# A hybrid decoder layer: the router's token tiles and the low part of b1 made by VectorE alone

**Trace summary.** One profiled execution on the slowest core, in us unless ns is written; L12 is line 12 of the kernel. 1 busy time (PEld: TensorE's weight loads), 2 busy tenths in 40 slices (PEclk: granted clock), 3 DMA queues, 4 the chain that ended last, 5 costly groups with the idle time before them and its releaser, 6 DMA issues.

```text
span 1539.0 us, 21289 instructions
## 1 busy us (share of the span) xinstructions
PE 1450.6 (94%) x7112; PEld 1182.1 (77%) x7112; DVE 1314.7 (85%) x1370; ACT 989.1 (64%) x906; POOL 174.9 (11%) x100
## 2 busy tenths in 40 slices
PE   6998979699999999999999999999999999999991
PEld 4796769578888877888888888888877888888870
DVE  6543863779999999999999999999999999999991
ACT  4232662367777777777777777777777777777761
POOL 0000110301111111111111111111111111111101
PEclk9998989699999999999999999999999999999995
DMA  7732023589999999999999999999999999999924
GB/s 269 217 115 98 1 57 109 192 302 357 365 363 368 364 366 367 365 363 371 366 369 374 365 366 368 356 366 365 367 358 367 365 365 363 366 369 364 369 89 139
DMA packets 74146, 468.82 MB, mean 305 GB/s; under 512 B 9141, under 2 KB 11606, under 8 KB 22966
## 3 DMA queue, kind: packets, MB, share of 16 engines
q1 hardware_dynamic: 64886, 434.71, 74.6%
q0 software_dynamic: 9216, 33.56, 8.5%
HBM read 443.08 MB, written 25.16 MB: 304 GB/s over the span
## 4 chain that ended last, share of the span: by engine, by line
PE 87%; DVE 4%; DMA 4%; ACT 2%; issue 1%; POOL 0%; SPq 0%; POOLq 0%; ACTq 0%; DVEq 0%
PE psum L930 24%; PE psum L931 23%; PE psum L936 23%; PE psum L945 3%; DMA band_dram<-band_rows 2%; PE psum L967 2%; PE psum L1591 2%; PE psum L975 2%; PE psum L1592 2%; PE psum L1593 2%; PE psum L956 2%; PE psum L1612 1%; PE psum L1614 1%; PE psum L1613 1%; DMA fin<-acc_dram 0%
## 5 line engine op out<-in xcount | busy, mean ns | idle before, releaser
L554 DVE TENSOR_TENSOR w_lo<-ring,w_hi 128x2048 fp32r<-128x2048 f32 x384 | 872.7, 2288 | 51.7 <-ACT w_hi L545 48.4
L545 ACT ACTIVATE w_hi<-ring 128x2048 fp32r<-128x2048 f32 x384 | 735.5, 1916 | 167.4 <-PE psum L936 152.7
L930 PE MATMUL psum<-w_hi,xe_hi 128*128 128x512 f32 x1024 | 416.7, 407 | 1.7 <-issue 1.2
L931 PE MATMUL psum<-w_hi,xe_lo 128*128 128x512 f32 x1024 | 401.8, 392 | 0.0
L936 PE MATMUL psum<-w_lo,xe_hi 128*128 128x512 f32 x1024 | 274.8, 390 | 0.2 <-DVE w_lo L554 0.2
L930 PEld LDWEIGHTS psum<-w_hi,xe_hi 128*128 128x128 f32 x1024 | 193.1, 189 | 61.3 <-issue 24.7
L936 PEld LDWEIGHTS psum<-w_lo,xe_hi 128*128 128x128 f32 x1024 | 192.3, 188 | 41.5 <-DVE w_lo L554 0.6
L931 PEld LDWEIGHTS psum<-w_hi,xe_lo 128*128 128x128 f32 x1024 | 193.5, 189 | 36.0
L930 PE MATMUL psum<-w_hi,hid_hi 128*128 128x512 f32 x512 | 205.9, 402 | 1.4 <-DVE hid_lo L820 1.4
L931 PE MATMUL psum<-w_hi,hid_lo 128*128 128x512 f32 x512 | 200.3, 391 | 0.0
L632 POOL DMA_INDIRECT xe<-u_dram,slot_token x32 | 74.0, 2312 | 611.0 <-DVE slot_row L792 591.6
(11 more groups left out here) (238 smaller groups left out, 1556.3 us busy)
## 6 DMA issues: line engine op xcount, KB each, us to landing
ring<-stream SPq DMA_DIRECT2D x399, 1024.0 KB, 7.4
acc_dram<-h SPq DMA_DIRECT2D x5, 512.0 KB, 5.0
h<-x SPq DMA_DIRECT2D x1, 2048.0 KB, 10.3
u_dram<-u SPq DMA_DIRECT2D x4, 512.0 KB, 2.7
fin<-acc_dram SPq DMA_DIRECT2D x4, 512.0 KB, 6.9
y<-fin SPq DMA_DIRECT2D x4, 512.0 KB, 2.6
band_dram<-band_rows SPq DMA_DIRECT2D x1, 1532.0 KB
bias<-band_dram SPq DMA_DIRECT2D x1, 1024.0 KB, 5.7
```

The source lines that it names most:

```text
L545: nc.scalar.activation(w_hi[parts][:, :], ring[ringslot][:, :], ACT.Copy).then_inc(hi_done, 1)
L554: nc.vector.tensor_tensor(w_lo[parts][:, :], ring[ringslot][:, :], w_hi[parts][:, :].bitcast(F32), ALU.subtract).then_inc(lo_done, 1)
L930: MM(outs[n], xh[:, k0 + i, :], wh[:, i, cols], start=(first and i == 0), stop=False)
L931: MM(outs[n], xl[:, k0 + i, :], wh[:, i, cols], start=False, stop=False)
```

**Starting point.**

| | before |
|---|---|
| time, median of 3 runs | 1541.84 us (1541.46 to 1542.44) |
| span of the profiled execution | 1539.0 us |
| TensorE busy | 1450.6 us (94%) |
| VectorE busy | 1314.7 us (85%) |
| ScalarE busy | 989.1 us (64%) |
| GpSimd busy | 174.9 us (11%) |
| chain that ended last, by engine | PE 87%, DVE 4%, DMA 4%, ACT 2% |

**Computes.**

```python
u = rmsnorm(h, norm_ffn_g)                    # (512, 1024)
logits = u @ w_router + b_router              # 32 experts
top_val, top_idx = lax.top_k(logits, 4)
gate = softmax(top_val)
# tokens are sorted by expert, padded per expert to blocks of 128 rows
def expert_block(xb, e):
    hid = clamped_swiglu(xb @ w1[e] + b1[e])  # 1024 -> 2048 -> 1024
    return hid @ w2[e] + b2[e]                # 1024 -> 1024
h = h + segment_sum(expert_block(...) * gate)
y = rmsnorm(h, norm_final_g)
```

**Change tried.** VectorE makes all four tiles of u2. ScalarE no longer scales tiles 2 and 3, and turns tile 3 right after tile 2. GpSimd's two multiplications are gone, and so is its subtraction for the low part of b1, which VectorE makes after it has added the b2 terms to tiles 2 and 3 of h. The stores of u2 wait for VectorE's semaphore for all four tiles.

```diff
@@ -311,7 +311,7 @@
             sem, ("vec_loaded", "band_ps", "band_made", "pads_made", "ss_ps", "rstd_made",
                   "rstd_t_ps", "rstd_tok_made"))
         dt_row_made, dt_t_ps, mask_rounded = map(sem, ("dt_row_made", "dt_t_ps", "mask_rounded"))
-        wr_scaled, u_scaled, u_late = map(sem, ("wr_scaled", "u_scaled", "u_late"))
+        wr_scaled = sem("wr_scaled")
         sq_summed, trash_stored, incl_loaded = map(sem, ("sq_summed", "trash_stored", "incl_loaded"))
         b2_hi_done, b2_lo_done, gates_made, gates_hi_made = map(
             sem, ("b2_hi_done", "b2_lo_done", "gates_made", "gates_hi_made"))
@@ -395,11 +395,7 @@
             act.wait_ge(h_made, 2 * N_OUT)
             squares(1, slice(768, D))
             turned(2)
-            act.wait_ge(h_rms, 1)
-            for t in (2, 3):
-                A_(u2[t][:, :], h[:, t, :], ACT.Copy, scale=rms2[:, t:t + 1]).then_inc(u_scaled, 1)
-                if t == 2:
-                    turned(3)
+            turned(3)
             act.wait_ge(b1_loaded, 32)
             A_(b1_hl[:, :], b1_raw[:, :], ACT.Copy).then_inc(b1_hi_done, 1)
             act.wait_ge(top_made, 1)
@@ -417,7 +413,7 @@
             step(V.tensor_tensor(rms2[:, :], ssq2[:, 0:TT], ssq2[:, TT:2 * TT], ALU.add))
             V.tensor_scalar(rms2[:, :], rms2[:, :], 1.0 / D, EPS, ALU.mult, ALU.add).then_inc(h_mean, 1)
             dve.wait_ge(h_rms, 1)
-            for t in range(2):
+            for t in range(TT):
                 V.scalar_tensor_tensor(u2[t][:, :], h[:, t, :], rms2[:, t:t + 1], ffn_g[:, :],
                                        ALU.mult, ALU.mult).then_inc(u_made, 1)
 
@@ -610,18 +606,6 @@
             pool.wait_ge(h_mean, 1)
             G.tensor_tensor(rms2[:, :], rms2[:, :], power[:, 0:TT], ALU.pow).then_inc(h_rms, 1)
 
-            for t in (2, 3):
-                if t == 2:
-                    pool.wait_ge(h_rms, 1)
-                else:
-                    pool.wait_ge(u_late, 1)
-                pool.wait_ge(u_scaled, t - 1)
-                G.tensor_tensor(u2[t][:, :], u2[t][:, :], ffn_g[:, :], ALU.mult).then_inc(u_late, 1)
-            pool.wait_ge(u_late, 2)
-            pool.wait_ge(b1_hi_done, 1)
-            G.tensor_tensor(b1_hl[E:2 * E, :], b1_raw[E:2 * E, :], b1_hl[E:2 * E, :].bitcast(F32),
-                            ALU.subtract).then_inc(b1_lo_done, 1)
-            pool.wait_ge(b1_lo_done, 1)
 
 
 
@@ -863,6 +847,11 @@
                     dst = h[:, t, :].rearrange("p (n c) -> p n c", n=2)
                     V.tensor_tensor(dst, dst, psum[:, b:b + 2, :], ALU.add).then_inc(acc_made, 1)
 
+            def bias_low():
+                dve.wait_ge(b1_hi_done, 1)
+                V.tensor_tensor(b1_hl[E:2 * E, :], b1_raw[E:2 * E, :], f(b1_hl[E:2 * E, :]),
+                                ALU.subtract).then_inc(b1_lo_done, 1)
+
             def a_pass(base, first):
                 for e in range(2):
                     slot_masks(e, base + e)
@@ -875,10 +864,13 @@
                     slot_scalars(e, base + e)
                 if first:
                     constants(2)
+                    bias_low()
                 select(0, 0)
                 for j in range(EARLY * first, 4):
                     c = LEAD + j
                     if j == max(2, EARLY * first):
+                        if first:
+                            dve.wait_ge(b1_lo_done, 1)
                         x_part(base, 0, 0)
                         x_part(base, 0, 1, HT)
                     low_of(dve, EXPERT_SLOT[j], base * PER_EXPERT + (c + 1), c % SPLITS)
@@ -1129,10 +1121,7 @@
             sp.dma_start(b1_raw[E:2 * E, :], b1[:, :]).then_inc(b1_loaded, 16)
             second_load(sp, EARLY - 1)
             for t in range(TT):
-                if t < 2:
-                    sp.wait_ge(u_made, t + 1)
-                else:
-                    sp.wait_ge(u_late, t - 1)
+                sp.wait_ge(u_made, t + 1)
                 sp.dma_start(u_dram[t * P:(t + 1) * P, :], u2[t][:, :]).then_inc(u_stored[t // 2], 16)
             moe_sync(sp)
 
```

**Forecast.** Bound: a single chain from last logits to gather and first expert, mostly VectorE's work, not TensorE throughput. Terms: -5.6 + 0.2 + 0.2 = -5.2 us, giving 1536.6 us, range 1534.2 to 1539.4 us.

**After the run.** Run time stayed within half a per cent, down by 0.31%.

| | before | after |
|---|---|---|
| time, median of 5 runs | 1541.84 us (1540.39 to 1542.45) | 1536.09 us (1535.25 to 1537.86) |
| ratio after / before | | 0.9969, 95% interval 0.9958 to 0.9980 |
| span of the profiled execution | 1539.0 us | 1536.0 us |

The kernel is 0.31% faster by that ratio; the medians themselves differ by 5.75 us (0.37%), inside the interval.

The account below looks back on a forecast made before the run.

Parts of the forecast that it names:

- What was to come back: Router, VectorE: logits addition (2.19 us) and 16-column subtraction (3.91 us), held by GpSimd, fall to about 0.3 and 0.2: 5.6 us back.
- The two further token tiles: Router, VectorE before the logits: two more products, 2.48 us, fill its idle 2.27 us; 0.2 us shows.
- ScalarE turning the last tile 1.3 us sooner: Router: the logits are ready before VectorE's products end at about 283.95, so VectorE sets the pace for the first time.
- The low part of b1 on VectorE: Before the first xe_lo: costs VectorE about 2.4 us where it idled 2.21 us; 0.2 us shows.
- The stores of the token tiles: The gather's other condition, all token tiles stored, is met earlier than before; no size given.
- the expert loop: After the first gather: begins 5.2 us sooner, runs on behind the chain without waiting for transfers, otherwise unchanged.
- The case against: The two VectorE instructions are slow for another reason: nothing comes back, about 1543 us; no chance of its own given.
- the two additions: VectorE's added work, two more token-tile products and b1's low part: 0.2 us each, or up to 1.5 us if nothing returns.

**Why the prediction was right.**

**The main cause.** Two VectorE instructions on the chain from logits to gather, each with both inputs in SBUF, were held until the GpSimd instruction running beside them, which reads SBUF (the on-chip buffer with the kernel's tiles) as well, had ended. With GpSimd's work gone they fell from 2.19 to 0.29 us and from 3.91 to 0.17 us, 5.64 us in sum, and the first gather is issued 5.61 us sooner. Putting two useless GpSimd instructions that read SBUF beside them, with all else as in the changed kernel, brought back 2.33 and 3.91 us and the old time (1.0003 of the kernel before, 0.9991 to 1.0015). With two GpSimd memsets there instead, which read nothing, they stayed at 0.29 and 0.17 us. The Trainium skill, "SBUF — State Buffer", section "Who interferes with whom", states that a VectorE instruction with two SBUF inputs contends with a GpSimd instruction that reads SBUF and not with one that only writes it, since its second input comes through a read interface that both share, and that the shared ports are an exclusive lock. The traces agree: 2.33 us beside GpSimd's reading instruction of 2.34 us, 0.29 us beside a memset.

**The time.** The forecast was 1536.6 us in 1534.2 to 1539.4; measured were 1536.09 us, and 1536.77 us when the same kernel was measured again. The forecast gain of 5.2 us stands against ratios of 0.9969 and 0.9966, 4.8 and 5.2 us of 1541, and against medians that differ by 5.75 and 4.52 us. Agreement to a few tenths of a microsecond is luck; the range and the direction are not.

**What was to come back** was put at 1.9 + 3.7 us, and came at 1.90 + 3.74 us. The evidence was there before the change: VectorE's odd durations ended 0.14 and 0.04 us after GpSimd's instructions, while a neighbour of the same shape took 0.29 us. That neighbour has an input in PSUM (the matmul results' buffer) and began just before GpSimd's second product, so it gave the undisturbed length; that two SBUF inputs are needed for the hold it couldn't show.

**The two further token tiles** were to fill VectorE's idle 2.27 us and show with 0.2 us. They filled it: VectorE's tiles end at 283.99, 4.87 us after they start, and the logits multiplication starts 4.80 us after the first tile, against 4.75 us before. They show with 0.05 us; the 0.2 us was too high.

**ScalarE turning the last tile 1.3 us sooner** was right: it starts 0.21 us ahead of VectorE's first token tile, where it started 1.05 us after it. It brings nothing that shows by itself: with it in place and GpSimd busy the time is the old one. It only let VectorE's tiles set the pace.

**The low part of b1 on VectorE** was to cost 0.2 us of its 2.4. It takes 2.28 us; with it cut to one column the kernel took 0.9970 of the time before against 0.9966 with it, and the profiles show 0.26 us when the gather lands early. When the gather lands late VectorE waits again after it. Whether it ever helps to make the gather late was not settled.

**The stores of the token tiles**, which the gather waits for as well, were to be done earlier than before: the last is issued at 284.0 us, where it was issued at 286.1.

**What the prediction did not have.** It held the expert loop to begin 5.2 us sooner and to be otherwise unchanged. The stretch from gather to loop varies from execution to execution by more than the small terms. The first gather landed after 5.5 to 7.1 us, 1.6 us apart for one and the same kernel. The first expert matmuls still run at a granted clock of 0.50 (1.2 GHz), where it has been since 284 us, and from the first of them to the next chunk that ScalarE could split took 4.51 us in the profile before, 4.98 and 5.55 us in two of the changed kernel, and 4.9 to 5.6 us in those of the other kernels. Measured from VectorE's first token tile, the first expert matmul came 4.2 and 5.5 us sooner in the two profiles of the changed kernel, and that next chunk 3.8 and 4.4 us sooner. The first of them accounts for its span, 3.0 us shorter than before: 5.6 us gained in the router, 0.1 us lost in the mixer, some 1.4 us in the gather, 0.5 us in the slow matmuls, and 0.6 us after the last expert's outputs (they start at 1501.47 in place of 1505.06 us, 3.6 us sooner, the end 3.0).

**The case against** was priced too high: if nothing came back, the two additions were to show with up to 1.5 us, but the only terms given for them are 0.2 us each, and measured they are 0.05 and at most 0.26 us.

**Where the gain would have been lost.** The change needs both halves. With b1 alone moved to VectorE the kernel took 0.9981 of the time before (0.9968 to 0.9993) and its first gather was issued 3.74 us sooner. With the token tiles alone moved, GpSimd's b1 subtraction found another victim: a token tile took 5.5 us in place of 1.28, and the gather came only 1.36 us sooner (ratio 0.9994, 0.9980 to 1.0007).

**What to carry to other kernels.**

When a small VectorE instruction takes several times what its neighbours of the same shape take, compare its end with the end of the GpSimd instruction beside it. If it ends just after, by no more than its own undisturbed time, the price is the rest of GpSimd's instruction, whatever the size of VectorE's. Work given to GpSimd beside a chain of such VectorE instructions isn't free, and moving it earlier only changes which of them waits: here 4.7 us of VectorE's own work, nearly all in time in which it waited anyway, replaced 10 us of GpSimd's and 2.3 us of ScalarE's and gained 5 us. Compare stretches between two events of the same trace, since whole spans of two executions differed by microseconds that had nothing to do with the change.

**What the runs showed of the hardware.**

- A GpSimd memset, which reads nothing, left VectorE's instructions with two SBUF inputs alone (0.29 and 0.17 us), but a conversion of 128x32 elements with one SBUF input ended only with it, after 1.82 us in place of 0.18. The Trainium skill, "SBUF — State Buffer", section "Who interferes with whom", names copies, casts and operations of a tensor with a scalar among the instructions that can take the shared pair of ports, when their operands meet conditions; with this one conversion the trace agrees.
- The wait goes both ways: GpSimd's 4.49 us subtraction took 5.23 us when VectorE's token tile had begun first, and in the kernel before the first of its two equal products took 3.41 us and the second 2.34, where VectorE's tiles ran on for 1.19 us after the first had begun.
- The same holds stand in the mixer, where the change did nothing. Timeline of the kernel before:

```profile
145.67 1.04 POOL L1170 TENSOR_TENSOR xdt<-x_tok,dt 128x512 f32<-128x512 f32 x1 [131.23 <-ACT x_tok L1272]
145.88 0.86 DVE L1488 TENSOR_TENSOR smax<-smax,vec 128x2 f32<-128x2 f32 x1
...
146.79 1.04 POOL L1173 TENSOR_TENSOR xdd<-xdt,dend 128x512 f32<-128x512 f32 x1
146.96 0.90 DVE L1490 TENSOR_SCALAR nmax<-smax 128x2 f32<-128x2 f32 x1
...
177.91 1.04 POOL L1170 TENSOR_TENSOR xdt<-x_tok,dt 128x512 f32<-128x512 f32 x1 [9.46 <-DVE mix L1534]
178.05 0.29 DVE L1500 TENSOR_TENSOR mix<-psum,rden 128x128 f32<-128x128 f32 x1
```

  Two elements per partition take 0.86 us with two SBUF inputs, and 0.90 us with one tensor input and a constant, where the same two instructions take 0.16 and 0.17 us a little later (149.27 and 149.66) with GpSimd at rest. The instruction with one input in PSUM keeps its 0.29 us, though GpSimd's had begun 0.14 us before it. What these holds cost the whole kernel was not measured.
- The first indirect gather took 5.5 or 7.1 us from issue to landing in two profiles of the same kernel. Where it landed late, the four stores of h issued beside it did as well: their median was 6.1 to 6.4 us in the three profiles with a late gather and 5.3 to 5.6 us in the five others. What makes the difference was not found.
